# Holding c in PSUM for the expert dot products, with the other PSUM users on fewer banks

### What is the reference?

```python
a = rmsnorm(h)
qd, kd, vd, qs, ks, vs = split(a @ w_in)
h += concat(diff_attn(qd, kd, vd), stick_break(qs, ks, vs)) @ w_out   # chunk-causal
c = rmsnorm(h)
s = einsum('thpd,pnd->thpn', c @ w_query, sub_keys)     # 8 heads, two sides of 128 keys
idx, g = best 16 of the pairs of the best 16 of each side, and the softmax of their sums
u = expert_u[idx]                                       # 128 rows of 1,024 for each token
act = gelu(einsum('td,thkd->thk', c, u))
h += einsum('thk,thkd->td', g * act, expert_v[idx])     # 128 more rows for each token
h += (p @ w_ple) * sigmoid(rmsnorm(h) @ w_pgate)
y = rmsnorm(h)                                          # beside y, the new k and v rows
```

### What was edited?

From tile 2 on, once the first two rows of a tile are done, the dots read c from `z_ps[:, 0, :]`, into which ScalarE copies it (`show_c`). What that half of `z_ps` held moves: heads and tokens are turned in a pair of banks that replaces `group_ps` and `out_ps`; gate and samples share banks of the pair and of the other half, with other waits. From tile 4 on every z uses `z_ps[:, 1, :]` alone: a score waits for the exponent that read the one before, the scores stand two rows apart, and z of the first stick-breaking head is copied to SBUF (`keep_z`). c has one SBUF buffer instead of two from tile 2 on; the other holds the kept z. Some load semaphores are merged.

```diff
+SHOWN, ROWS_UNSHOWN, WIDE = 2, 2, 4
-        group_ps = psum("group_ps", [P, W])
-        out_ps = psum("out_ps", [P, W])
+        pair_ps = psum("pair_ps", [P, D])
+        group_ps, out_ps = pair_ps[:, 0:W], pair_ps[:, W:2 * W]
+        c_shown_ps, z_kept_row = z_ps[:, 0, :], c_rows[1][:, :]
-        s_k_ps, s_mix_ps = z_ps[:, 0, 0:W], z_ps[:, 0, W:2 * W]
-        s_score_ps = (z_ps[:, 1, 0:KEYS], z_ps[:, 1, W:W + KEYS], group_ps[:, 0:KEYS])
-        s_turn_ps = s_fold_ps = out_ps
-        gate_ps, ple_ps = z_ps[:, 0, :], z_ps[:, 1, :]
+        s_k_ps, s_mix_ps = z_ps[:, 1, 0:W], z_ps[:, 1, W:2 * W]
+        s_score_ps = (group_ps[:, 0:KEYS], s_k_ps[:, 0:KEYS], group_ps[:, 0:KEYS])
+        s_turn_ps, s_fold_ps = out_ps, s_mix_ps
+        gate_ps, ple_ps = pair_ps[:, :], z_ps[:, 1, :]
...
+        def turn_ps(t):
+            return z_ps[:, 0, :] if t < SHOWN else pair_ps[:, :]
+        def c_row(t):
+            return c_rows[t if t < SHOWN else 0][:, :]
...
             def attention_scores(i, j, n):
-                if j < 2:
+                if i >= WIDE:
+                    if j == 0:
+                        pe.wait_ge(expo_done, 2 * n)
+                    elif j < 5:
+                        pe.wait_ge(prob_done, 4 * n + j)
+                    else:
+                        pe.wait_ge(z_kept, n - 4 * WIDE + 1)
+                elif j < 2:
...
+            def attending_wide_step(e, m):          # TensorE
+                go(attend_at(e, m, 0))
+                attention_scores(i, 0, n)
+                go(attend_at(e, m, 2))
+                attention_scores(i, 1, n)
+                go(attend_at(e, m, 4))
+                attention_scores(i, 2, n)
+                go(attend_at(e, m, 6))
+                attention_scores(i, 3, n)
...
+                attention_scores(i, 4, n)           # at row 8
...
+                attention_scores(i, 5, n)           # at row 10
...
+            def show_c(e):                          # ScalarE
+                act.wait_ge(c_done, e + 1)
+                act.wait_ge(u_used, ROWS * e)
+                nc.scalar.copy(c_shown_ps, c_row(e)).then_inc(c_shown, 1)
+            def keep_z(i, n):
+                act.wait_ge(z_done, 6 * n + 5)
+                act.wait_ge(expo_done, 2 * n)
+                nc.scalar.copy(z_kept_row[:, 0:(i + 1) * P], z_ps[:, 1, 0:(i + 1) * P]).then_inc(z_kept, 1)
...
             def dot(r):                             # VectorE
-                row = u_rows[r % U_RING][:, :]
-                nc.vector.tensor_tensor_reduce(row, row, c_rows[e % 2][:, :], 1.0, 0.0, ALU.mult, ALU.add,
+                row, c = u_rows[r % U_RING][:, :], c_row(e)
+                if e >= SHOWN and r % ROWS >= ROWS_UNSHOWN:
+                    dve.wait_ge(c_shown, e - SHOWN + 1)
+                    c = c_shown_ps
+                nc.vector.tensor_tensor_reduce(row, row, c, 1.0, 0.0, ALU.mult, ALU.add,
```

More of the change, by code:

```diff
@@ L263, in attend_and_sum_experts @@
         z_ps = psum("z_ps", [P, 2, D])
-        group_ps = psum("group_ps", [P, W])
-        out_ps = psum("out_ps", [P, W])
-        turn_ps, acc_ps = z_ps[:, 0, :], z_ps[:, 1, :].rearrange("p (a n) -> p a n", n=W)
+        pair_ps = psum("pair_ps", [P, D])
+        group_ps, out_ps = pair_ps[:, 0:W], pair_ps[:, W:2 * W]
+        acc_ps = z_ps[:, 1, :].rearrange("p (a n) -> p a n", n=W)
+        c_shown_ps, z_kept_row = z_ps[:, 0, :], c_rows[1][:, :]
         qT_ps, score_ps = group_ps, out_ps
-        s_k_ps, s_mix_ps = z_ps[:, 0, 0:W], z_ps[:, 0, W:2 * W]
-        s_score_ps = (z_ps[:, 1, 0:KEYS], z_ps[:, 1, W:W + KEYS], group_ps[:, 0:KEYS])
-        s_turn_ps = s_fold_ps = out_ps
-        gate_ps, ple_ps = z_ps[:, 0, :], z_ps[:, 1, :]
+        s_k_ps, s_mix_ps = z_ps[:, 1, 0:W], z_ps[:, 1, W:2 * W]
+        s_score_ps = (group_ps[:, 0:KEYS], s_k_ps[:, 0:KEYS], group_ps[:, 0:KEYS])
+        s_turn_ps, s_fold_ps = out_ps, s_mix_ps
+        gate_ps, ple_ps = pair_ps[:, :], z_ps[:, 1, :]
         def z_at(i, c):
@@ L276, in z_at, with stick_scores @@
                 return sum_ps[:, c % 2 * W:c % 2 * W + 2 * P]
-            return z_ps[:, 1, c % 2 * W:c % 2 * W + 3 * P] if i == 2 else z_ps[:, c % 2, 0:(i + 1) * P]
+            if i == 0:
+                return z_ps[:, c % 2, 0:P]
+            return z_ps[:, 1, c % 2 * W:c % 2 * W + (i + 1) * P] if i < WIDE else z_ps[:, 1, 0:(i + 1) * P]
+        def stick_scores(i, s):
+            return z_kept_row[:, 0:(i + 1) * P] if i >= WIDE and s == 0 else z_at(i, s)
+        def turn_ps(t):
+            return z_ps[:, 0, :] if t < SHOWN else pair_ps[:, :]
+        def c_row(t):
+            return c_rows[t if t < SHOWN else 0][:, :]
         def query_banks(t):
@@ L297, in attend_and_sum_experts @@
         lambda_sums = p_stat[:, 5:7]
-        ident_in = sem("ident_in")
-        masks_in = sem("masks_in")
-        lambdas_in = sem("lambdas_in")
+        ident_and_gain_in = sem("ident_and_gain_in")
+        masks_and_lambdas_in = sem("masks_and_lambdas_in")
         filled = sem("filled")
@@ L308, in attend_and_sum_experts @@
         rope_in = [sem(f"rope_in{n}") for n in range(2)]
-        p_gain_in = sem("p_gain_in")
         w_in_sem = [sem(f"w_landed{g}") for g in range(6)]
@@ L366, in attend_and_sum_experts @@
         z_done = sem("z_done")
+        z_kept = sem("z_kept")
+        c_shown = sem("c_shown")
         max_done = sem("max_done")
@@ L485, in _ @@
             sp.dma_start(early.x, ins["x_all"][0:P, :]).then_inc(p_x_in, 16)
-            sp.dma_start(const.ident, ins["identity"]).then_inc(ident_in, 16)
+            sp.dma_start(const.ident, ins["identity"]).then_inc(ident_and_gain_in, 16)
             sp.dma_start(mix_gain[:, :], bass.AP(ins["g_mix"].tensor, 0, [[1, P], [P, KC]]),
-                         allow_slow_non_contiguous=True).then_inc(p_gain_in, 16)
+                         allow_slow_non_contiguous=True).then_inc(ident_and_gain_in, 16)
             for g in (QD, KD, QS, KS, VD, VS):
@@ L496, in _ @@
             for dst, name in ((const.chunk_mask, "chunk_mask"), (const.strict_mask, "strict_mask")):
-                sp.dma_start(dst, ins[name]).then_inc(masks_in, 16)
+                sp.dma_start(dst, ins[name]).then_inc(masks_and_lambdas_in, 16)
             sp.dma_start(vectors.rearrange("p a d -> p (a d)"), bass.AP(ins["lambdas"].tensor, 0, [[0, P], [1, P]])
-                         ).then_inc(lambdas_in, 16)
+                         ).then_inc(masks_and_lambdas_in, 16)
             for dst, src in ((sub_gain[:, :], bass.AP(ins["g_subln"].tensor, 0, [[0, P], [1, 64]])),
@@ L864, in project_to @@
                 half_done[0] = max(half_done[0], end)
-            pe.wait_ge(ident_in, 16)
+            pe.wait_ge(ident_and_gain_in, 32)
             project_to(halves_by(-ROWS))
-            pe.wait_ge(masks_in, 32)
+            pe.wait_ge(masks_and_lambdas_in, 48)
             pe.wait_ge(tables_in, 48)
@@ L877, in turn @@
                 for k in range(KC):
-                    mm = nc.tensor.transpose(turn_ps[:, k * P:(k + 1) * P], src[:, k * P:(k + 1) * P], const.ident)
+                    mm = nc.tensor.transpose(turn_ps(t)[:, k * P:(k + 1) * P], src[:, k * P:(k + 1) * P], const.ident)
                 mm.then_inc(turned, 1)
@@ L895, in turn_tokens @@
             def turn_tokens(t):
-                turn(c_rows[t % 2], (c_done, t + 1), t, 2)
+                turn(c_row(t), (c_done, t + 1), t, 2)
             def queries(t, g):
@@ L1005, in weigh_values @@
                 mm.then_inc(out_done, 1)
+            def attending_wide_step(e, m):
+                i, n = e + 1, 4 * e + 4 + m
+                go(attend_at(e, m, 0))
[6 more added lines that the diff above has]
+                attention_scores(i, 3, n)
+                go(attend_at(e, m, 7))
+                turn_weights(i, m, 0, n, 0)
+                go(attend_at(e, m, 8))
+                turn_weights(i, m, 0, n, 1)
+                attention_scores(i, 4, n)
+                go(attend_at(e, m, 9))
+                weigh_values(i, m, 0, n)
+                turn_weights(i, m, 1, n, 0)
+                go(attend_at(e, m, 10))
+                attention_scores(i, 5, n)
+                turn_weights(i, m, 1, n, 1)
+                go(attend_at(e, m, 11))
+                weigh_values(i, m, 1, n)
+                go(attend_at(e, m, 12))
+                turn_weights(i, m, 2, n, 0)
+                go(attend_at(e, m, 13))
+                turn_weights(i, m, 2, n, 1)
+                go(attend_at(e, m, 14))
+                weigh_values(i, m, 2, n)
+                go(attend_at(e, m, 15))
+                turn_weights(i, m, 3, n, 0)
+                go(attend_at(e, m, 16))
+                turn_weights(i, m, 3, n, 1)
+                weigh_values(i, m, 3, n)
             def attending_step(e, m):
+                if e + 1 >= WIDE:
+                    return attending_wide_step(e, m)
                 i, n = e + 1, 4 * e + 4 + m
@@ L1048, in turn_cached @@
                     pe.wait_ge(s_k_taken, 4 * b + m)
```

(102 more changed lines are left out.)

### What does the profiler show before the change?

How to read it: one execution, slowest core, us unless ns; L and a number is a source line. 1 busy time by engine, 2 the same in 40 slices (tenths; PEclk the granted TensorE clock), 3 DMA queues, 4 the chain that set the end, 5 groups by cost and what they waited for, 6 DMA issues and landing times.

```text
span 4107.5 us, 32683 instructions
## 1 busy us (share of the span) xinstructions
PE 3268.0 (80%) x9308; PEld 1569.7 (38%) x9308; DVE 2887.2 (70%) x5788; ACT 1180.9 (29%) x2300; POOL 2766.3 (67%) x2355
## 2 busy tenths in 40 slices
PE   7776888976977887887778778878887886868877
PEld 4442333443424433443344334434443442323333
DVE  2257888765777677768776878687868687677774
ACT  3441121332124213421352145214521342111111
POOL 0014777656777777777787777777777666577784
PEclk9888899987999999999899999999998998889998
DMA  5257899989999999999999999999999999899995
GB/s 192 87 170 272 321 367 353 370 322 378 337 360 386 353 354 366 381 339 356 356 352 338 360 366 366 329 360 370 354 358 356 353 377 396 314 336 377 377 375 212
DMA packets 456944, 1380.69 MB, mean 336 GB/s; under 512 B 49216, under 2 KB 119744, under 8 KB 455744
## 3 DMA queue, kind: packets, MB, share of 16 engines
q0 software_dynamic: 331776, 1208.11, 77.8%
q1 hardware_dynamic: 98784, 147.78, 10.2%
q10 hardware_dynamic: 26208, 22.72, 1.6%
HBM read 1350.11 MB, written 28.31 MB: 336 GB/s over the span
## 4 chain that ended last, share of the span: by engine, by line
PE 31%; POOL 28%; DMA 14%; issue 12%; DVE 11%; ACT 3%; SPq 1%; ACTq 0%; POOLq 0%; DVEq 0%
POOL u_ring L736 14%; POOL v_ring L752 14%; PE sum_ps L940 11%; DMA v_ring<-expert_v_in,idx_tile 6%; DMA u_ring<-expert_u_in,idx_tile 6%; PE z_ps L883 5%; PE z_ps L835 3%; DVE u_ring L1893 3%; PE sum_ps L835 2%; PE z_ps L973 2%; DVE neg_max L2158 1%; DVE acc L1907 1%; DMA qd<-qk_turned 1%; PE out_ps L1003 1%; PE z_ps L1158 1%
## 5 line engine op out<-in xcount | busy, mean ns | idle before, releaser
L940 PE MATMUL sum_ps<-v_ring,diag 128*128 128x512 f32 x3100 | 1645.4, 666 | 580.0 <-DMA v_ring<-expert_v_in,idx_tile 462.2
L1893 DVE CUSTOM_DVE_ANT_0 u_ring<-u_ring,c_rows 128x1024 f32<-128x1024 f32 x1152 | 1406.2, 1226 | 633.5 <-DMA u_ring<-expert_u_in,idx_tile 622.9
L736 POOL DMA_INDIRECT u_ring<-expert_u_in,idx_tile x1152 | 1359.7, 1180 | 668.7 <-DVE dots L1893 305.3
L752 POOL DMA_INDIRECT v_ring<-expert_v_in,idx_tile x1152 | 1357.3, 1178 | 351.1 <-issue 329.2
L940 PEld LDWEIGHTS sum_ps<-v_ring,diag 128*128 128x128 f32 x3100 | 596.5, 208 | 1371.9 <-DMA v_ring<-expert_v_in,idx_tile 741.2
L1907 DVE SCALAR_TENSOR_TENSOR acc<-v_ring,coef,acc 128x1024 f32<-128x1024 f32 x368 | 473.7, 1287 | 10.7 <-DMA v_ring<-expert_v_in,idx_tile 10.5
L1446 ACT ACTIVATE diag<-ident,coef 128x128 f32<-128x128 f32 x775 | 285.9, 397 | 650.6 <-PE sum_ps L940 574.0
L835 PE MATMUL z_ps<-weights,arena 128*128 128x512 f32 x672 | 311.8, 615 | 17.0 <-ACT arena L1458 8.8
L883 PE MATMUL z_ps<-weights,arena 128*128 128x512 f32 x672 | 297.9, 597 | 1.1 <-ACT arena L1404 1.1
L835 PEld LDWEIGHTS z_ps<-weights,arena 128*128 128x128 f32 x672 | 131.6, 199 | 181.4 <-issue 160.4
L883 PEld LDWEIGHTS z_ps<-weights,arena 128*128 128x128 f32 x672 | 127.6, 192 | 156.7 <-issue 152.8
(11 more groups left out here) (250 smaller groups left out, 3195.7 us busy)
## 6 DMA issues: line engine op xcount, KB each, us to landing
u_ring<-expert_u_in,idx_tile POOLq DMA_INDIRECT x1152, 6.5
v_ring<-expert_v_in,idx_tile POOLq DMA_INDIRECT x1152, 6.5
weights<-w_in_in SPq DMA_DIRECT2D x6, 2048.0 KB, 18.4
u_ring<-w_query_in SPq DMA_DIRECT2D x16, 512.0 KB, 4.5
v_ring<-w_query_in SPq DMA_DIRECT2D x16, 512.0 KB, 8.0
weights<-w_out_in SPq DMA_DIRECT2D x2, 4096.0 KB, 24.2
weights<-w_query_in SPq DMA_DIRECT2D x1, 8192.0 KB, 53.9
qk_turned<-arena ACTq DMA_DIRECT2D x28, 256.0 KB, 8.5
```

The source lines that it names most:

```text
L736: pool.indirect_dma_start(u_rows[r % U_RING][:, :], None, ins["expert_u"], bass.IndirectOffsetOnAxis(ap=idx_tile[:, e % 2, at:at + 1], axis=0)
L752: pool.indirect_dma_start(v_rows[g % V_RING][:, :], None, ins["expert_v"], bass.IndirectOffsetOnAxis(ap=idx_tile[:, e % 2, at:at + 1], axis=0)
L940: mm = nc.tensor.matmul(sum_ps[:, half * W:(half + 1) * W], diag[:, by_tensor[g] % DIAGS, :], v_rows[g % V_RING][:, half * W:(half + 1) * ...
L1893: nc.vector.tensor_tensor_reduce(row, row, c_rows[e % 2][:, :], 1.0, 0.0, ALU.mult, ALU.add, dots[:, s % 2, r % TOP:r % TOP + 1]).then_inc ...
```

### How fast was the old version?

| | before |
|---|---|
| time, median of 3 (lowest to highest) | 4105.63 us (4103.78 to 4117.13) |
| time of the profiled execution | 4109.4 us |
| span of its trace | 4107.5 us |
| granted TensorE clock, mean | 0.916 |
| busy: TensorE | 3268.0 us (80%) |
| busy: VectorE | 2887.2 us (70%) |
| busy: GpSimd | 2766.3 us (67%) |
| busy: ScalarE | 1180.9 us (29%) |
| HBM traffic over the span | 336 GB/s |
| chain that ended last | PE 31%, POOL 28%, DMA 14%, issue 12%, DVE 11% |

### What was expected?

From tile 2 on GpSimd, issuing the gathers, was taken as full and the DMA engines as nearly full. 4105.6 us - 60 for freed gathers + 15 for copies and waits = 4061 us, within 3995 to 4115 us.

### What happened to the run time?

The kernel now needs 2.3% less time.

| | before | after |
|---|---|---|
| time, median (lowest to highest) | 4106.71 us (4103.78 to 4117.13), 4 runs | 4013.22 us (4010.24 to 4015.93), 4 runs |
| ratio, 95% interval | | 0.9768 (0.9749 to 0.9786) |
| span of the trace | 4107.5 us | 4011.9 us |
| granted TensorE clock, mean | 0.916 | 0.919 |
| busy: GpSimd | 2766.3 us | 2543.0 us |

The account below looks back on a forecast made before the run.

Parts of the forecast that it names:

- The main cause: From tile 2 on: gathers begun inside a dot with both inputs in SBUF are held, 1.92 us against 0.95 beside a PSUM reduction.
- The size of the hold: Last stage: about 0.20 us of a 1.15 us gather held up, 0.12 us to go; 39 us in 480, 8%.
- The ceiling: From tile 2 on: DMA engines have 3 to 6% left; 4.5% of some 2700 us is 120 us, half counted, 60 us.
- The price: Copies of c per tile, 16 copies of a z, score waits on the only bank in tiles 4 to 7: 15 us net.
- The rival named in the forecast: Single bank stalls TensorE and VectorE 2 us on each of four softmaxes of 16 steps: 128 us, 4173 us; slower, chance 0.17.

### Why was the forecast half of what came?

**The main cause, as forecast.** A dot product with both inputs in SBUF kept a gather of GpSimd's that began inside it from going on until the dot had ended. With c in PSUM that stops: of gathers that began 0.1 to 1.0 us into a dot 464 of 467 were held before (they took over 1.05 us, where one that is not held takes 0.94), and 2 of 429 after. Putting the second input back into SBUF, with the rest of the change kept, took the kernel from 0.9768 back to 1.0049 of the time before; so the operand's place is worth 115 us. Taking the second input away in the kernel before, with no bank moved, gained 134 us.

By the Trainium skill, "SBUF — State Buffer", section "Who interferes with whom", a VectorE instruction with two SBUF inputs contends with a GpSimd instruction that reads SBUF, and one with at most one SBUF input, outside the two-port modes, does not. The counts above agree, with gathers that read their indices, `idx_tile`, from SBUF: 464 of 467 against 2 of 429, and 0 of 583 for a plain sum with one SBUF input.

**The size of the hold, right in sum, in part by luck.** The forecast took 0.12 us off each gather from tile 2 on. The traces show 0.11 us there (a mean of 1.18 us before and 1.07 after), and 217 us less over all gathers. It is a net figure. Counting the time over 0.95 us by what VectorE was doing when the gather began, dots held 387 us before and 86 after, its adds of v rows into `acc`, which have two SBUF inputs, 33 before and 135 after: of the 301 us that the dots gave up, 102 came back at the adds, where freed gathers now begin. The forecast had no term for that; it also took a smaller part of the hold to be the dots' (0.12 us of a gather, where the traces show 0.16 from tile 2 on), and the two came out even.

**The ceiling, halved; this step failed.** The forecast said that the DMA engines had only 3 to 6% left (its rows show 3 to 4%), took 4.5% of some 2700 us, 120 us, as the most that could be gained, and counted half of it, 60 us, since these engines idle for other reasons too. The runs showed 115 us, nearly twice the term. No row stood behind the half. The idle time did in the main stay: from tile 2's first row to the middle of tile 8's the busy share went only from 0.96 to 0.97. But traffic rose there by 3%, from 359 to 370 GB/s, most of it without more busy time; so idle time that stays was no reason to halve the gain. In tile 2's routing 371 GB/s flowed at a share of 0.95 where the dots had one input, and 354 at the same share before. Over the span the gathers' packets took 77.8% of 4107.5 us before and 78.4% of 4011.9 us after, 1.6% less time for the same bytes. Why packets took less time isn't shown. That the whole 120 us lies near 115 is therefore no proof of the ceiling; its 2700 us should also have been some 2900, from the first row of tile 2 to the end of the span.

What did keep the gain down is seen between the changed kernel and the one with the second input back in SBUF. The gathers took 203 us less time, and 115 reached the end. Most of the rest came back as GpSimd waiting until a dot had freed a u buffer, 463.3 us instead of 325.6. It wasn't lost to waits for data: the dots waited for u rows 398.6 us instead of 502.8. What held the dots back instead was not tested by a run of its own.

**The price, about right in sum, wrong in its place.** 15 us were counted for the copies and for the single bank of tiles 4 to 7; with the dots out of SBUF the rest of the change cost 0.5%, 20 us (0.28 to 0.71%, 11 to 29 us). It isn't spread over tiles 4 to 7. Between the kernel before and the changed one with the second input back in SBUF, the attention of tiles 4 and 5 took 192.7 and 204.8 us against 194.7 and 201.5, that of tile 6 205.5 against 210.4, and that of tile 7 210.4 against 229.9. The rival named in the forecast, stalls of 2 us at each of 64 softmaxes behind the single bank, 128 us in all, is thus there in the main in one tile, at 20 us. In tile 7 VectorE waited 39.1 us for scores instead of 28.0, with the second input back in SBUF 39.2, so this wait is the new order's and not the dots'. GpSimd waited 58.4 us for dots instead of 22.5, with the second input back 37.2. Traffic was down to 324 GB/s. There the freed gathers bring nothing: 231.8 us with c in PSUM, 229.9 with the second input in SBUF. Whether the single bank or the wider spacing of the scores costs this was not tried apart.

### What carries over to other kernels?

Where GpSimd issues gathers back to back, look at which VectorE operations they start in: here a long operation with two SBUF inputs cost them, and one that read an operand from PSUM didn't, at the same length on VectorE (1217 against 1227 ns). Price such a change by the held time of the gathers, less what the next operation with two SBUF inputs takes back (here 102 of 301 us), and expect that part of it turns into waits elsewhere. Test it alone, by taking the second input away. Don't cap or halve the gain by a busy share of the DMA engines: here it went from 0.96 to 0.97 while traffic rose by 3%. And pay for the PSUM space where there is slack: here tile 7's attention, the widest, gave 21 us back.

### What did the runs show of the hardware?

When a gather began within a dot out of SBUF decided what it cost, in the kernel before. The 65 that began up to 0.03 us after the dot took 0.95 us on average, none was held, and the dots grew from 1.22 to 1.27 us. Of those that began 0.1 to 1.0 us into it, 464 of 467 were held, and ended 0.82 us after the dot (median; 0.81 with the second input put back). Of those that began later still, in the last 0.2 us or so, 6 of 378 took over 1.05 us.

The other way round the dot was not lengthened: in the same kernel 689 dots out of SBUF began while a gather had been running for more than 0.05 us; they took 1.22 us on average, and none over 1.25.

The DMA engines' busy share and their traffic are not proportional: in tile 2's routing 0.95 went with 354 GB/s before and with 371 where the dots had one input; in tile 8's rows 0.97 went with 369 before and 0.99 with 382 after.
